# Moving the experts' stationary parts by 32 to 256 bytes, modulo 512, against the streamed weights

## The edit

Four of the six buffers get a distance from the arena's start, modulo 512: `xehi` 32, `xelo` 64, `ehhi` 128, `ehlo` 256. `whi`, `wlo`, `ehhi_last` and `ehlo_last` stay where they are. What lies behind `ehlo` moves up by 256 bytes. No instruction is added, removed or reordered.

```diff
-        def take(name, shape, dt=F32):
+        def take(name, shape, dt=F32, shift=None):
+
             at = -(-room[0] // 32) * 32
+            if shift is not None:
+                at += (-(-arena // 32) * 32 + shift - at) % 512
             n = 1
...
         whi = take("whi", [P, 4, 1024], F32R)
         wlo = take("wlo", [P, 4, 1024], F32R)
-        xehi = take("xehi", [P, KC, CAP], F32R)
-        xelo = take("xelo", [P, KC, CAP], F32R)
-        ehhi = take("ehhi", [P, 4, CAP], F32R)
-        ehlo = take("ehlo", [P, 4, CAP], F32R)
+        xehi = take("xehi", [P, KC, CAP], F32R, 32)
+        xelo = take("xelo", [P, KC, CAP], F32R, 64)
+        ehhi = take("ehhi", [P, 4, CAP], F32R, 128)
+        ehlo = take("ehlo", [P, 4, CAP], F32R, 256)
```

## The computation

```python
logits = (x @ router_w) + router_b
top_val, top_idx = lax.top_k(logits, TOP_K)              # 2 of 8
top_w = jax.nn.softmax(top_val, axis=-1)
combine = jnp.sum(jax.nn.one_hot(top_idx, 8) * top_w[..., None], axis=-2)
for e in range(8):
    out = out + combine[..., e:e + 1] * (
        (jax.nn.silu(x @ w_gate[e]) * (x @ w_up[e])) @ w_down[e])
```

## The kernel as it stood

| | us |
|---|---|
| median of 3 runs (1488.94 to 1491.47) | 1490.5 |
| the profiled execution, its time | 1488.56 |
| its span, first to last instruction | 1486.7 |
| PE busy | 1434.7 (96%) |
| DVE busy | 1193.5 (80%) |
| ACT busy | 1020.7 (69%) |

### Profiler output for the unedited kernel

One profiled execution on the slowest core, in us unless ns is written; L12 is line 12 of the kernel. 1 busy time (PEld: TensorE's weight loads), 2 busy tenths in 40 slices (PEclk: granted clock), 3 DMA queues, 4 the chain that ended last, 5 costly groups with the idle time before them and its releaser, 6 DMA issues.

```text
span 1486.7 us, 20369 instructions
## 1 busy us (share of the span) xinstructions
PE 1434.7 (96%) x7380; PEld 1200.9 (81%) x7386; DVE 1193.5 (80%) x1384; ACT 1020.7 (69%) x1259; POOL 53.1 (4%) x41
## 2 busy tenths in 40 slices
PE   7969999999999899999999999999999999999997
PEld 5856999987887788878888888888888888888885
DVE  5556555555767599989999999999999999999996
ACT  5644444445435288877888888888788888888885
POOL 0120000000111000000000000000000000000000
PEclk9989999999999999999999999999999999999999
DMA  9193353446301999999999999999999999999980
GB/s 348 49 338 113 118 204 133 142 160 212 113 8 46 394 366 378 387 325 378 384 344 394 396 343 390 397 362 368 396 387 347 394 391 340 396 394 343 393 311 16
DMA packets 186718, 434.75 MB, mean 292 GB/s; under 512 B 5520, under 2 KB 13856, under 8 KB 186656
## 3 DMA queue, kind: packets, MB, share of 16 engines
q1 hardware_dynamic: 182736, 425.61, 77.5%
q0 software_dynamic: 2160, 7.87, 2.2%
q10 hardware_dynamic: 1760, 0.45, 0.2%
HBM read 427.62 MB, written 6.29 MB: 292 GB/s over the span
## 4 chain that ended last, share of the span: by engine, by line
PE 90%; DVE 6%; ACT 2%; issue 1%; POOL 1%; DMA 0%; POOLq 0%; SPq 0%; ACTq 0%; DVEq 0%
PE ps L1185 21%; PE ps L1187 21%; PE ps L1186 21%; PE ps L880 3%; PE ps L878 3%; PE ps L879 3%; PE ps L717 2%; PE ps L718 2%; PE ps L719 2%; PE ps L1203 2%; PE ps L862 1%; PE ps L863 1%; PE ps L864 1%; DVE flo L1764 1%; PE ps L1023 1%
## 5 line engine op out<-in xcount | busy, mean ns | idle before, releaser
L2221 DVE TENSOR_TENSOR wlo<-ring,whi 128x1024 fp32r<-128x1024 f32 x672 | 811.7, 1224 | 61.0 <-ACT whi L1540 12.8
L1540 ACT ACTIVATE whi<-ring 128x1024 fp32r<-128x1024 f32 x672 | 714.1, 1066 | 168.1 <-PE ps L1187 167.6
L1185 PE MATMUL ps<-whi,xehi 128*128 128x512 f32 x896 | 354.1, 395 | 1.8 <-DVE wlo L2221 1.5
L1187 PE MATMUL ps<-wlo,xehi 128*128 128x512 f32 x896 | 349.8, 390 | 0.0
L1186 PE MATMUL ps<-whi,xelo 128*128 128x512 f32 x896 | 349.6, 390 | 0.0
L1185 PEld LDWEIGHTS ps<-whi,xehi 128*128 128x128 f32 x896 | 168.6, 188 | 35.9 <-DVE wlo L2221 1.6
L1187 PEld LDWEIGHTS ps<-wlo,xehi 128*128 128x128 f32 x896 | 168.6, 188 | 35.6
L1186 PEld LDWEIGHTS ps<-whi,xelo 128*128 128x128 f32 x896 | 168.9, 188 | 33.7
L1764 DVE TENSOR_TENSOR flo<-ring,fhi 128x1024 fp32r<-128x1024 f32 x78 | 95.2, 1224 | 92.6 <-ACT fhi L1367 92.6
L1185 PE MATMUL ps<-whi,ehhi 128*128 128x512 f32 x384 | 151.6, 395 | 0.0
L1187 PE MATMUL ps<-wlo,ehhi 128*128 128x512 f32 x384 | 149.7, 390 | 0.0
(11 more groups left out here) (335 smaller groups left out, 1682.5 us busy)
## 6 DMA issues: line engine op xcount, KB each, us to landing
ring<-exp_w_gate_dram SPq DMA_DIRECT2D x56, 2048.0 KB, 9.9
ring<-exp_w_up_dram SPq DMA_DIRECT2D x56, 2048.0 KB, 9.9
ring<-exp_w_down_dram SPq DMA_DIRECT2D x56, 2048.0 KB, 10.0
ring<-ffn_w_gate_dram SPq DMA_DIRECT2D x5, 2048.0 KB, 8.9
ring<-ffn_w_up_dram SPq DMA_DIRECT2D x5, 2048.0 KB, 8.9
ring<-ffn_w_down_dram SPq DMA_DIRECT2D x5, 2048.0 KB, 7.8
ring<-w_in_o_dram SPq DMA_DIRECT2D x5, 2048.0 KB, 7.8
ring<-w_in_e_dram SPq DMA_DIRECT2D x3, 2048.0 KB, 18.5
```

Source lines behind the costliest of these rows:

```text
L1185: mm(bank, hi, whi[:, q, cols], start=start, stop=False)
L1187: return mm(bank, hi, wlo[:, q, cols], start=False, stop=stop)
L1540: A(whi[:, q, :], ring[:, place(n), q * 1024:(q + 1) * 1024], ACT.Copy).then_inc(whi_ready, 1)
L2221: V.tensor_tensor(wlo[:, q, :], ring[:, place(MOE + r), q * 1024:(q + 1) * 1024], whi[:, q, :].bitcast(F32), ALU.subtract).then_inc(wlo_re ...
```

## On the chip

The kernel now needs 1.1% more time.

The changed kernel takes 1506.95 us in the median (1506.07 to 1508.05, 4 runs), against 1490.99 for the kernel before: ratio 1.0112, 95% interval 1.0097 to 1.0126, so 16.0 us slower. The profiled execution took 1507.53 us, its span 1505.6 (before: 1488.56 and 1486.7). Lines of the changed kernel are 3 further: 1188 to 1190 are the three matmuls.

The account below looks back on a forecast made before the run. PE's own pace was taken to bound the experts, with slack in transfers, ACT and DVE. 3840 matmuls by 4.8 ns add 18.4 us to 1490.5, giving 1508.9, rounded 1509 us; range 1468 to 1520 us.

Parts of the forecast that it names:

- Bound: Experts 2 to 6: PE sets the time, busy 119.39 of 119.49 us; transfers, ACT and DVE have slack.
- The term: Gate/up and down matmuls on moved buffers: each takes 231.5 ns instead of 226.7, +4.8 ns.
- The sum: All eight experts: 3840 matmuls by 4.8 ns, 18.4 us, all on the path.
- The matmul behind the last slot: After the last down slot's slow 233.9 ns, the kernel before returns to 226.7 ns at once; used against no effect.
- The choice of the row: Gate/up and down: 231.5 ns taken from the trace stretch with distances 96 and 192, the nearest on the positive side.
- Rival 1: Moved matmuls: distance doesn't matter, 226.7 ns belongs to the experts' loop; time stays 1490.5 us; chance 0.17.
- the doubt about the region: Last down slot: its slowness might come from lying before the streamed buffers, in `con`, a coarser address than the distance.
- Rival 2: Weight loads beside the stream: staggering avoids shared banks, gate/up falls below 226.7 ns; 1470 or 1449 us; chance 0.27.
- Rival 3: Gate/up: only `xehi` loads at 32 cost, 12.5 us, 1503 us; counted within the slower case's 0.56.
- Rival 4: Moved gate/up and down matmuls: all lose 7.2 ns, 27.6 us, 1518 us; counted within the slower case's 0.56.
- ACT and DVE at nothing: Writes to moved buffers cost nothing, hidden under PE's matmuls; large conversions stay at ACT's 1066 and DVE's 1223 ns.

Follow-up runs that it names:

- the halves: Changed kernel with only `xehi`, `xelo` moved (`ehhi`, `ehlo` explicitly at 0): 1502.97 us; with only `ehhi`, `ehlo` moved: 1497.93 us.
- the first trial: Changed kernel without shifts of their own for `ehhi` and `ehlo`, which followed `xelo` to 64 instead of 0: 1507.3 us, ratio 1.0115.

## Looking back

### Why the prediction came out as it did

- **Bound.** PE's own pace sets the experts' time: shown. An expert grew by 2.23 us, PE without a gap, ACT and DVE as busy as before.
- **The term.** Gate and up: +4.8 ns predicted, +4.7 measured over a run of 72. Down: +4.8 predicted, +6.2 measured, too small: some 1.6 us over the 1152 matmuls. The last slots stayed as they were.
- **The sum**, 18.4 us, came out close partly by luck. The experts took 17.8 us more in the trace. Down alone would have pushed it above 18.4, but 48 of the 88 24-matmul runs of gate and up stand behind the turning transposes, and there the kernel before was not at 226.7 ns: those 48 runs average 231.5 ns before and 235.1 after, only 3.6 more, which takes back 1.3 us. The prediction read its fast pace from two unbroken runs and gave it to all. Between the medians the change is 16.0 us; 1509 was forecast and 1507 measured.
- **The matmul behind the last slot** is "back at 226.7 at once" in the experts that were read (761.51 and 1000.51). One expert later it takes some 8 matmuls (1119.99).
- **The choice of the row** was right in size for gate and up for a weak reason. The value came from "nearest distances on the positive side", as if the cost were smooth between 96 and 192, and as if the row showed these two alone. It isn't, and it doesn't: one load in three of the earlier trace rows is at 480, all loads at 32 cost 6.5 ns, at 192 only 2.7, and the changed kernel's mixture of 64 and 32 happens to settle at 231.4.
- **Rival 1, no effect of the distance.** Refuted by the halves, and the doubt about the region by the run with the last slot at 0. The rule of the Trainium skill, page "SBUF — State Buffer", section "Who interferes with whom" (two independent read ports, PE never waits), gives a sum of 0; the runs speak against it for fp32r, with 226.7 ns at distance 0 and 233.2 at 32, with the same instructions. The measurement decides.
- **Rival 2, staggering is faster.** No measured distance is below 226.7 ns. The 10.7 ns over the bf16 matmul are not won back by any of them.
- **Rival 3, odd multiples of 32.** Refuted: 64, 128 and 160 are slow.
- **Rival 4, all as slow as the worst row.** Not so here: 231.4 and 232.9 ns stay below 233.9, and the time below 1518 us. With both parts at one distance, 16, 32 and 64 come near it (233.2 to 233.4).
- **ACT and DVE at nothing.** Held: 1066 and 1224 ns. ACT's wait for PE grew by 11 us (14 predicted). DVE's wait for ACT grew from 8.4 to 50.5 us, which was not predicted and cost nothing.
- **Not seen at all:** the period of 256 (`ehlo` at 256 was in truth at the fast distance, and only `ehhi` at 128 slowed down), the some 8 matmuls that the train needs in many runs before it settles, and that one distance can have two lasting paces (233.4 and 226.7 ns at 16).

What is shown is that the distance between the loaded and the streamed buffer changes the pace, that every run at 0 and 256 ended at the fast one, and that the place alone does nothing. `whi` and `wlo` always stood at the same place modulo 512, so the experts' runs cannot tell whether a load's distance from the stream beside it counts or that from its own moving operand. What in the memory or in PE does it stays open. That two reads meet in a bank was my picture for rival 2; the best distance being 0 does not fit its simple form, and no run here looks inside.

### What to carry to other kernels

Where matmuls with 512 fp32r columns run back to back, each has its own weight load and all blocks are multiples of 512 bytes apart, as here, put the stationary and the moving buffers at the same address modulo 256; a pad of some bytes per stage was worth 4 us of 1490 here, and the wrong shifts cost 16. For 256 moving columns nothing is shown to gain by it. Check it with the timeline from start to start over a long run of matmuls, and over more than one run, since starts differ and near distance 0 one run can be fast and the next slow: busy time and durations barely show it. And when a trial asks for "no shift", compute where the allocator then puts the buffer, since the first trial here moved what it meant to leave.

### What was not expected of the hardware

- A shift of 8 bytes is enough: 226.7 to 230.8 ns.
- Settled intervals are not noisy but repeat to about 1 ns in short cycles (226, 229, 232 ns at 192 and at 448), and do so while ACT and DVE read and write `ring`, `whi` and `wlo` beside them.
- At distance 0 fp32r takes 226.7 ns where bf16 takes 216.0. The Trainium skill, page "TensorE: Matmul & The Clock Gate", section "Wait — 56ns, not 53.3ns?", puts back-to-back matmuls at the 2.4 GHz clock at N / 2.4 + about 2.5 ns from start to start, 215.7 ns for 512 columns. The bf16 row, at a granted clock of 1.00, agrees with it; the fp32r runs at the same clock do not, by 11.0 ns at best.
